# A two-layer decoder step on one core: the start, the end of a turn, the conv tails and the last rows reordered

### Which function is being tuned?

```python
for layer in range(2):
    hp, hs = _rmsnorm(xp, norm_mix[layer]), _rmsnorm(xs, norm_mix[layer])
    if layer == 0:
        yp, kp, vp, pp = _even_mixer(hp, ...)    # h @ w_in_a, attention || pooling, @ w_out_a
        ys, ks_, vs, ps = _even_mixer(hs, caches)
    else:
        yp, cp, sp = _gdn_mixer(hp, ...)         # h @ w_in_c, conv of width 4, chunked delta rule, @ w_out_c
        ys, cs_, ss = _gdn_mixer(hs, state)
    xp, xs = xp + yp, xs + ys
    xp = xp + _swiglu(_rmsnorm(xp, norm_ffn[layer]), wg, wu, wd)
    xs = xs + _swiglu(_rmsnorm(xs, norm_ffn[layer]), wg, wu, wd)
return _rmsnorm(xp, norm_final), _rmsnorm(xs, norm_final), ...   # and keys, values, pool, conv and delta states

def _short_conv(xr, hist, w):
    xx = jnp.concatenate([hist, xr], axis=1)
    y = conv(xx, w)                              # per channel
    return jax.nn.silu(y), xx[:, -(CONV_WIDTH - 1):]     # the last three rows are an output: the conv tails
```

### What does the change do?

The diff has seven parts. (1) `x_prompt` comes in four loads of two column tiles each (rows of 1 KB) in place of four of 128 tokens, with the first weight block ahead of the last two. (2) Transposes, the first pass of product 0 and the sum of squares alternate by tile; PE itself adds each `sq` with the matrix of ones (16 matmuls) and POOL's first adding is gone; DVE's copies and `h_lo` alternate. (3) `histT` is copied before the fifth `w_lo`. (4) A product that asks for tiles as they come runs all three passes over all tiles but the last, then the three over the last; product `N_IN_C` becomes such a product. (5) In a turn, ACT's level 4 stands ahead of the last tap of k, DVE's `w_lo` behind level 5, PE's sixth 16 ahead of p5 and sixth 17 ahead of the transposes of kn. (6) The tails stay in SBUF (`tails`) and are transposed once after the last head; POOL stores them. (7) In the last 8 down products PE transposes blocks 0 and 1 of the y tile before between products, the last `sq` goes straight into the sum, and the scaling and stores are spread over ACT, DVE, POOL and SP.

```diff
@@ SP @@
-            for b in range(QB):
-                sp.dma_start(x_tok[:, b], a["x_prompt"][0, b * P:(b + 1) * P, :]).then_inc(x_in[b], 16)
+            def load_x(g):
+                cols = slice(2 * g * P, 2 * (g + 1) * P)
+                sp.dma_start(x_tok[:, :, cols], a["x_prompt"][0].rearrange("(b p) d -> p b d", p=P)[:, :, cols]).then_inc(x_in[g], 16)
...
-            for n in range(4):
+            load_x(0)
+            load_x(1)
+            load_a(0)
+            load_x(2)
+            load_x(3)
+            for n in range(1, 4):
                 load_a(n)
...
-                if a_on:
-                    sp.wait_ge(ga["act"].sem, ga["act"].at("z_v", ha))
-                    sp.dma_start(o["conv_prompt"]...[ha], z_rows[0:3]).then_inc(zr_stored, 16)
-                    sp.dma_start(o["conv_sample"]...[ha], z_rows[3:11]).then_inc(zr_stored, 16)
@@ PE, product @@
+                early = kt - 1 if hi_at else kt
+                for part, ks in [(part, range(early)) for part in range(3)] + [(part, range(early, kt)) for part in range(3)]:
+                    w, x, ready = passes[part]
+                    if part == 2 and 0 in ks:
                         pe.wait_ge(w_lo_made, n + 1)
@@ PE, last_tiles (new; called for the last 8 down products) @@
+                for m in range(KD):
+                    product(base + m, m % 2, kt, g_hi, g_lo, **ready)
+                    if m:
+                        pe.wait_ge(y_fin_made, m)
...
+                        for b in (0, 1):
+                            turn_y(m - 1, b)
...
+                pe.wait_ge(acc_read, N_ALL)
+                for m in range(4):
+                    turn_y(m, 3)
+                pe.wait_ge(ss_added, KD * 5 - 1)
+                pe.wait_ge(sq_made, KD * 5)
+                for c in range(QB + 1):
+                    for src in (ssum, sq[:, (KD - 1) % 2]):
+                        mm = nc.tensor.matmul(acc[0:rows_c, 3, 2 * c:2 * c + 2], src[:, c * P:c * P + rows_c], ones[:, 0:2], ...)
+                Z.done("sums", mm)
...
@@ PE, start @@
+            for m in range(KD):
+                if m + 2 < KD:
+                    turn_x(m + 2)
+                pe.wait_ge(h_hi_made, m + 1)
+                first_product(0, m)
+                pe.wait_ge(sq_made, m + 1)
+                for b in range(2):
+                    mm = nc.tensor.matmul(aux[:, 2 + b, 0:TH], ones, sq[:, m % 2, b * TH:(b + 1) * TH], start=m == 0, stop=m == KD - 1)
+                mm.then_inc(ss_added, 1)
+            for k in range(KD):
+                pe.wait_ge(h_lo_made, k + 1)
+                first_product(1, k)
+            pe.wait_ge(w_lo_made, 1)
+            for k in range(KD):
+                last = first_product(2, k)
@@ PE, turn @@
-                if a_on:
-                    tail_rows(A, ha, "v", n0 - 1, 2)
...
                     weights_product(15)
+                    weights_product(16)
...
-                    weights_product(16)
+                    weights_product(17)
                     if b_on:
                         b_wait("dve", "s_new")
                     turned("turn_k", 3, cols(kn))
...
-                    weights_product(17)
@@ ACT, turn @@
-                def rows_out(stage, name, r, h, n):
-                    stage.done(f"z_{name}", nc.scalar.activation(z_rows[0:11, r], acc[0:11, 2 * (n % 2), TH:TH + P], ACT.Copy))
+                def keep_tail(stage, name, r, h):
+                    stage.done(f"z_{name}", nc.scalar.activation(tails[:, r, :, h], zc[:, r, SEQ:CONV - 1 + T], ACT.Copy))
...
+                level(4)
                 if g_on:
                     last_tap(G, "k", 1, it, n0 + 1)
-                level(4)
@@ DVE, start @@
+            for m in range(KD + 2):
+                if m < KD:
+                    U.done(f"x{m}", nc.vector.tensor_copy(xT[:, m, 0:SEQ], aux[:, m % 2]))
+                if m >= 2:
+                    norm_tile(0, m - 2)
+                if m == KD - 1:
+                    convert(0, 0)
...
-            for n in range(3):
+            for n in range(2):
                 keep(n)
                 convert(n + 2, n % 2)
+            keep(2)
             A.done("histT", nc.vector.tensor_copy(histT[:]..., aux[:, 3, 0:480]))
+            convert(4, 0)
@@ DVE, turn @@
                 level(4)
-                if it:
-                    convert_c(n0 + 3)
...
+                level(5)
+                convert_c(n0 + 3)
@@ POOL @@
-            add_squares(0)
...
+            pool.wait_ge(z_made, 1)
+            for j in range(CONV - 1 + NS):
+                pool.dma_start(row.rearrange("(r h m) -> h r m", r=3, m=P), z_rows[j * GH:(j + 1) * GH]).then_inc(zr_stored, 16)
...
+            Z.done("y_tok4", nc.gpsimd.tensor_scalar(y_tok[0:NS, QB], y_tok[0:NS, QB], r_tok[0:NS, 2 * QB:2 * QB + 1], None, ALU.mult))
+            pool.dma_start(o["y_sample"]..., y_tok[0:NS, QB]).then_inc(stored, 16)
```

More of the change, by code:

```diff
@@ L662, in product @@
                 pe.wait_ge(w_hi_made, n + 1)
-                for part, (w, x, ready) in enumerate(((w_hi, xh, hi_at), (w_hi, xl, lo_at), (w_lo, xh, None))):
-                    if part == 2:
+                passes = ((w_hi, xh, hi_at), (w_hi, xl, lo_at), (w_lo, xh, None))
+                early = kt - 1 if hi_at else kt
+                for part, ks in [(part, range(early)) for part in range(3)] + [(part, range(early, kt)) for part in range(3)]:
+                    w, x, ready = passes[part]
+                    if part == 2 and 0 in ks:
                         pe.wait_ge(w_lo_made, n + 1)
-                    for k in range(kt):
+                    for k in ks:
                         if ready:
@@ L709, in _, with turn_x, first_product @@
             U.done("xs", tr)
[L710 removed]
+            def turn_x(m):
                 if m >= 2:
                     pe.wait_ge(up["dve"].sem, up["dve"].at(f"x{m - 2}"))
+                if m % 2 == 0:
+                    pe.wait_ge(x_in[m // 2], 16)
                 for b in range(QB):
[L714 to L715 removed]
                     tr = nc.tensor.transpose(aux[:, m % 2, b * P:(b + 1) * P], x_tok[:, b, m * P:(m + 1) * P], ident)
                 U.done(f"x{m}", tr)
[L718 removed]
+            def first_product(part, k):
+                w, x = ((w_hi, h_hi), (w_hi, h_lo), (w_lo, h_hi))[part]
+                for b in range(2):
+                    last = nc.tensor.matmul(acc[:, 2 * in_a_bank(0) + b, 0:TH], w[:, 0, k * P:(k + 1) * P], x[:, k, b * TH:(b + 1) * TH],
+                                            start=part == 0 and k == 0, stop=part == 2 and k == KD - 1)
+                return last
+            turn_x(0)
+            turn_x(1)
+            pe.wait_ge(up["dve"].sem, up["dve"].at("xs"))
+            for m in range(KD):
+                if m + 2 < KD:
+                    turn_x(m + 2)
+                if m == 0:
+                    pe.wait_ge(w_hi_made, 1)
+                pe.wait_ge(h_hi_made, m + 1)
+                first_product(0, m)
+                pe.wait_ge(sq_made, m + 1)
+                for b in range(2):
+                    mm = nc.tensor.matmul(aux[:, 2 + b, 0:TH], ones, sq[:, m % 2, b * TH:(b + 1) * TH], start=m == 0, stop=m == KD - 1)
[6 more added lines that the diff above has]
+                last = first_product(2, k)
+            last.then_inc(acc_full, 1)
             A, dve_at, act_at = at["pe"], at["dve"], at["act"]
@@ L844, in beside @@
                     A.done(f"dp_turned{p}", nc.tensor.transpose(acc[0:KEYS_B + 1, 3, 2 * NS:4 * NS], dec_p[0:2 * NS, KEYS_A:KEYS], ident[0:2 * NS, 0:2 * NS]))
-            product(0, 0, KD, h_hi, h_lo, **normed(0), pair=in_a_bank(0))
-            norm_sum(0)
             product(1, 1, KD, h_hi, h_lo, pair=in_a_bank(1))
@@ L936, in product_sixth @@
                     last.then_inc(acc_full, 1)
-            for j in range(6):
-                product_sixth(N_IN_C, 0, j)
+            product(N_IN_C, 0, KD, h_hi, h_lo, **normed(2))
             norm_sum(2)
```

208 lines of the change are left out of this document (101 added, 107 removed).

### Where does the old version spend its time?

One profiled execution on the slowest core, in us unless ns is written; L12 is line 12 of the kernel. 1 busy time (PEld: TensorE's weight loads), 2 busy tenths in 40 slices (PEclk: granted clock), 3 DMA queues, 4 the chain that ended last, 5 costly groups with the idle time before them and its releaser, 6 DMA issues.

```text
span 1551.7 us, 29100 instructions
## 1 busy us (share of the span) xinstructions
PE 1483.6 (96%) x11792; PEld 1443.5 (93%) x11792; DVE 804.3 (52%) x1243; ACT 551.0 (36%) x905; POOL 118.6 (8%) x122
## 2 busy tenths in 40 slices
PE   6899999999999999989999999999999999999997
PEld 5898899999999999988899888998999999999997
DVE  5555545444344334666666667666544433443443
ACT  4232323322222222454446554454442222221234
POOL 4000242100000000210000000000020000000002
PEclk8999999999999999998999999999999999999999
DMA  6333413653454332232133221222233233332322
GB/s 170 86 96 93 123 54 109 202 172 119 143 185 160 89 93 84 78 86 69 30 84 85 69 70 44 71 71 72 80 95 95 87 95 89 94 92 86 94 74 89
DMA packets 242709, 150.57 MB, mean 97 GB/s; under 512 B 5116, under 2 KB 238225, under 8 KB 242340
## 3 DMA queue, kind: packets, MB, share of 16 engines
q1 hardware_dynamic: 240992, 145.06, 32.4%
q0 software_dynamic: 1312, 4.26, 0.9%
q10 hardware_dynamic: 332, 0.24, 0.0%
HBM read 140.20 MB, written 26.50 MB: 107 GB/s over the span
## 4 chain that ended last, share of the span: by engine, by line
PE 87%; DVE 8%; ACT 2%; issue 2%; DMA 1%; ACTq 0%; DVEq 0%
PE acc L670 52%; PE acc L933 10%; PE aux L1026 5%; PE acc L731 5%; PE aux L766 1%; PE aux L789 1%; PE aux L1095 1%; PE aux L1007 1%; PE aux L1012 1%; PE aux L1072 1%; PE acc L974 1%; DVE w_lo L1635 1%; DVE y L1998 1%; ACT w_hi L1238 1%; PE aux L1017 1%
## 5 line engine op out<-in xcount | busy, mean ns | idle before, releaser
L1635 DVE TENSOR_TENSOR w_lo<-w_raw,w_hi 128x1024 fp32r<-128x1024 f32 x200 | 254.3, 1271 | 127.3 <-ACT w_hi L1238 121.0
L1238 ACT ACTIVATE w_hi<-w_raw 128x1024 fp32r<-128x1024 f32 x200 | 209.6, 1048 | 171.7 <-PE acc L670 148.4
L670 PE MATMUL acc<-h_hi,w_hi 128*128 128x260 f32 x1456 | 191.4, 283 | 4.8 <-ACT h_hi L1250 4.0
L670 PE MATMUL acc<-h_lo,w_hi 128*128 128x260 f32 x1456 | 191.6, 284 | 0.7 <-DVE h_lo L1642 0.7
L670 PE MATMUL acc<-h_hi,w_lo 128*128 128x260 f32 x1456 | 189.6, 283 | 0.0
L670 PEld LDWEIGHTS acc<-h_hi,w_hi 128*128 128x128 f32 x1456 | 181.3, 189 | 6.3 <-ACT h_hi L1250 4.9
L670 PEld LDWEIGHTS acc<-h_lo,w_hi 128*128 128x128 f32 x1456 | 182.3, 190 | 1.5 <-DVE h_lo L1642 1.5
L670 PEld LDWEIGHTS acc<-h_hi,w_lo 128*128 128x128 f32 x1456 | 181.1, 189 | 0.0
L670 PE MATMUL acc<-g_hi,w_hi 128*128 128x260 f32 x896 | 119.2, 284 | 9.0 <-ACT g_hi L1277 5.1
L2220 POOL TENSOR_TENSOR ssum<-ssum,sq 128x520 f32<-128x520 f32 x40 | 56.3, 1407 | 897.5 <-issue 783.7
L670 PEld LDWEIGHTS acc<-g_hi,w_hi 128*128 128x128 f32 x896 | 111.6, 188 | 11.4 <-ACT g_hi L1277 6.3
(11 more groups left out here) (328 smaller groups left out, 2091.2 us busy)
## 6 DMA issues: line engine op xcount, KB each, us to landing
w_raw<-in_w_ffn_gate SPq DMA_DIRECT2D x44, 512.0 KB, 3.8
w_raw<-in_w_ffn_up SPq DMA_DIRECT2D x44, 512.0 KB, 3.8
w_raw<-in_w_ffn_down SPq DMA_DIRECT2D x32, 512.0 KB, 4.0
w_raw<-in_w_in_c SPq DMA_DIRECT2D x32, 512.0 KB, 4.3
w_raw<-in_w_in_a SPq DMA_DIRECT2D x16, 512.0 KB, 4.1
w_raw<-in_w_ffn_down SPq DMA_DIRECT2D x16, 384.0 KB, 3.4
w_raw<-in_w_out_a SPq DMA_DIRECT2D x8, 512.0 KB, 4.0
s_in<-in_state_gdn SPq DMA_DIRECT2D x8, 512.0 KB, 4.2
```

Of the source, the lines that this page charges most:

```text
L670: last = nc.tensor.matmul(acc[:, 2 * pair + b, 0:TH], w[:, slot, k * P:(k + 1) * P], x[:, k, b * TH:(b + 1) * TH], start=part == 0 and k == 0,
L1238: nc.scalar.activation(w_hi[:, slot], w_raw[:, slot], ACT.Copy).then_inc(w_hi_made, 1)
L1635: nc.vector.tensor_tensor(w_lo[:, slot], w_raw[:, slot], w_hi[:, slot].bitcast(F32), ALU.subtract).then_inc(w_lo_made, 1)
```

### How long did it take before?

| | |
|---|---|
| median of 3 runs | 1555.22 us (1554.37 to 1564.06) |
| the profiled execution | 1553.49 us |
| its span | 1551.7 us |
| PE busy in the span | 1483.6 us (96%) |
| DVE, ACT, POOL busy | 804.3, 551.0, 118.6 us |
| granted TensorE clock, mean | 0.971 of full |

### What was predicted before the run?

PE, busy 96% of the span, was taken as the bound. From 1555.2 us, start -10.1, passes -6.1, turns -18.4, tails -0.5 and end 0 sum to -35.1, giving 1520, taken as 1519; range 1507 to 1534.

### Did it help?

Change in run time: -2.6%.

The changed kernel takes 1515.61 us in the median of four runs (1514.58 to 1517.33), beside 1554.8 for the kernel before; the ratio is 0.9735 (95% interval 0.9698 to 0.9773). Run again five times beside other experiments it took 1514.86 us (1512.68 to 1517.1). The profiled execution took 1514.58 us with a span of 1512.8, which is 38.9 less than the span before.

A forecast was written before the change was run, and what follows sets the result against it.

The forecast's parts named there:

- forecast case: Whole kernel: the summed terms hold, giving 1519 us, 1514 to 1524 of its own; chance 0.45.
- Start: From kernel start to attention scores: PE paces the tiles, scores at 42.0 us, low clock behind the history wait goes; -10.1 us.
- the clock behind the history wait: Four us after PE's wait for the history copy: a shorter wait there removes the 0.50 clock, 2.0 us won.
- the late load of the fifth block: First 50 us: loads, not PE, set the pace, or `h_lo` stays slow; start gives 3, total 1526; chance 0.12.
- Passes: First down products and N_IN_C: last tile's passes at the end remove waits for `g_hi` and `h_hi`; -6.1 us.
- Turns: Delta rule turns: 16.5 us of p4 waits and 8.5 of clock won, 6.6 of new `outer` waits lost; -18.4 us.
- the rule by the wait's length: PE's clock in the turns: waits near 1.1 us mostly keep 1.00, longer ones bring 0.5; two of seven stretches stay.
- Tails: 24 tail transposes leave PE: at most 3.4 us, taken as -0.5 us.
- End: Last products to last store: 14 more transposes cost 2.0, first store 2.0 sooner after last add; 0, bounds -2 and +2.
- The clock stays low in the turns: Rival: the new wait before `outer` keeps every 0.5 stretch; turns give 9.9, total 1527; chance 0.22.
- The change of a turn only moves the wait: Rival: `outer` to next turn is a chain of ACT and DVE, PE gains nothing in the turns; 1538; chance 0.03.
- the slower case: Rival: DVE's `w_lo` behind level 5 comes too late for PE in the next turn; above 1555; chance 0.02.

The follow-up runs named there:

- both together: Changed kernel with ACT's logarithm ahead of the tap and the sixteen narrow matmuls cut into two groups of eight: 1502.02 us, ratio 0.9658.
- level 4 alone: Kernel before, with only ACT's level 4 copy moved ahead of the last tap of k: 1543.81 us, ratio 0.9934.
- the second form of the transposes: Changed kernel with the 24 tail transposes back on PE, unread, the one for k behind sixth 16 instead of ahead of sixth 15: 1510.52 us.

### Why was the prediction right?

The forecast was 1519 us, and the time is 1515.6, inside the forecast case's own 1514 to 1524. By its steps:

- **Start.** Forecast -10.1, of which 2 for the clock behind the history wait. Measured 7.5 to the scores and 1.6 more up to the attention's output, 9.1. The tiles took 1.56 us (1.5 forecast), `h_lo` 0.75, the scores came at 42.6 (42.0 forecast), the clock was 1.00 to 50 us and beyond. That `h_lo` took 0.75 doesn't show why: with POOL busy beside it, it took 0.94 to 1.59 and the time was the same. The text didn't say how the term splits, and there its reasoning was thin: it named the late load of the fifth block as a rival, while that load was in fact late (ACT could start on the block at 45.21), and only the moved copy kept it off the path.
- **Passes.** Forecast -6.1; the waits went in full, and the whole passes cost some 6 to 7. Held.
- **Turns.** Forecast -18.4 and -0.5 for the tails, measured -22.3. The wait that took the place of the old one stands where it was said to, before `outer` and for the logarithm, with 4.9 us in this trace and 6.4 in the second against 6.6 forecast. PE's idle time in the turns fell from 22.8 to 10.4 us, 12.4, where the term had 9.9. The clock gave 17 us less at 0.50, 8.5 us of time, the term of the forecast to the tenth, and that is luck: I had two of the seven stretches behind p4 stay, and in fact all seven went (27 us at 0.50), while 10 us more of low clock came at other places of the same stretch of time, behind the narrow matmuls and at its start. The step that failed is the rule by the wait's length. Every wait of 1.9 to 2.7 us for p4 had a low stretch behind it before, but only five of seven with level 4 moved back (1.7 to 2.9 us), three of six waits of 2.4 us before `outer`, and two of six of 1.4 to 1.8; and the stretches that are left stand behind no wait. It has some truth as a share, none as a threshold.
- **Tails.** Forecast -0.5 by the length of 24 transposes. Put back they cost nothing that can be told, and the kernel with them is 4 to 5 us faster, with less low clock in its trace. As a term of the sum it had the wrong sign here; its price is too small to measure beside that, and that the transposes touch nothing else was not so.
- **End.** Forecast 0, and it is 0: -1.3 from the last add to the end, and +1.3 ahead of it, since six of the last products take 4.54 us each in place of 4.32 (2.0 forecast). First store at 5.6 us (6.0 forecast). Both halves are smaller than forecast. I had the prompt's stores as what ends the kernel; they stream for the 5.3 us forecast, but by the chain the sample's rows end it, POOL's scaling and store, and 1.0 us is lost there.
- **Rivals.** "The clock stays low in the turns" is half true, in another place than given. "The change of a turn only moves the wait" is out: the wait moved, and shrank to a third. Nothing spoke for the slower case; `w_lo` behind level 5 is never waited for.

### What carries over to other kernels?

When a short copy stands in an in-order queue behind an instruction that waits for somebody else, move the copy, and then look what the engine meets next: here that was a wait a third as long, for an instruction which could be moved in the same way. Where a load can be late, keep everything off the queue behind it that the critical engine needs; the new order of the start was worth 2.6 us without that and 7.5 with it. A loss can be hidden by a wait behind it: 12 us of low clock were worth 6, since the wait before `outer` grew by 5.6. Look at the next wait before you price an edit, and at the ones after it when two edits meet: both together gave 13.2 of the 17 us that the losses counted.

### What did the runs show of the hardware?

The lower clock is tied to the length of PE's waits only loosely. A stretch at 0.50 stood right behind seven of seven waits of 1.9 to 2.7 us before, five of seven of 1.7 to 2.9 us with level 4 moved back, three of six of 2.4 us (PE's sixths as before), two of six of 1.4 to 1.8 us (level 4 alone), two of five of 1.3 to 1.8 us (the passes whole), and none of twelve of 1.6 to 1.8 us in the kernels with the row cut (no logarithm moved) and with the second form of the transposes. With the logarithm moved it came with no such wait at all (mean clock 0.98). In the changed kernel it fell behind a row of sixteen matmuls of two columns; cut into two rows of eight, it no longer fell, in two kernels. But 24 small transposes elsewhere in the turns had the same effect with the row whole. Which of what PE does decides it, or whether the place of the row in time does, was not settled. In the attention, the traces of kernels that are alike there have 17 to 27 us at 0.50 in all; the difference is 5 us of time, which is of the size of the spread of the runs. That it makes that spread is likely but not shown, as only one run of each kernel was profiled.
